# Gate pieces one per tile, and another engine order in the last tile of a gated SSD and short-convolution decoder layer

### What is the reference?

```python
mod = c @ w_mod + b_mod
shift, scale, gate = jnp.split(mod, 3, axis=-1)
u = layer_norm(x) * (1 + scale[:, None, :]) + shift[:, None, :]
proj = u @ w_in                       # z, xbc, dt, sc_b, sc_c, sc_x, sc_g
xbc = jax.nn.silu(causal_depthwise_conv(xbc, conv_ssm_w, conv_ssm_b))
...                                   # chunked scan of 8 groups of 4 heads: decay = exp(...), state, y
yg = yg * lax.rsqrt(jnp.mean(yg * yg, axis=-1, keepdims=True) + RMS_EPS)   # per group
y_a = y.astype(x.dtype) @ w_branch_a
y_b = (jax.nn.silu(sc_g) * sc_b * v) @ w_branch_b
g_a, g_b = jnp.split(jax.nn.sigmoid(u @ w_gate + b_gate), N_BRANCH, axis=-1)
mixed = (g_a * y_a + g_b * y_b) @ w_out
return layer_norm(DN_ALPHA * x + gate[:, None, :] * mixed, ln_g, ln_b)
```

### What was edited?

Gate pieces and the order of the last tile.

The nine gate pieces are added one in each of nine tiles; before, four tiles added two each and one tile added one. In the last tile group 6's square moves ahead of the transposition of its y, its root on GpSimd moves from behind the low part of unit ("WA", 13) to behind that of ("WA", 12), the decay of group 7 with its exponential moves from before "Q" to behind the last transposition "T", and the early cast of ("WA", 13) moves behind the activation of the last convolution. A cast now waits for the last unit that really used its ring slot: units that are multiplied whole have no high part. (The units of the last tile, in order: P 23; WA 12; four of GT 0; WA 13; then whole ones with WA 14 and WA 15 among them.)

```diff
-    gate_mods = {5: (0, 1), 8: (2, 3), 11: (4, 5), 14: (6, 7), 17: (8,)}
+    gate_mods = {5: (0,), 7: (1,), 8: (2,), 10: (3,), 11: (4,), 13: (5,), 14: (6,), 16: (7,), 17: (8,)}
...
     i, g = 3 * GROUPS - 1, GROUPS - 1
-    jobs += [("P", i), ("yT", g - 1), ("A", g), ("Q", i), ("tap", i), ("hi", ("WA", 2 * g - 1, 0)), ("conv", i),
-             ("rms", g - 1), ("T", i - 1), ("WA", 2 * g - 2), ("GT", 0), ("T", i), ("WA", 2 * g - 1),
+    jobs += [("P", i), ("rms", g - 1), ("yT", g - 1), ("Q", i), ("tap", i), ("conv", i), ("hi", ("WA", 2 * g - 1, 0)),
+             ("T", i - 1), ("WA", 2 * g - 2), ("GT", 0), ("T", i), ("A", g), ("WA", 2 * g - 1),
              ("state", g), ("WB", 0), ("y", g), ("WB", 1), ("yT", g), ("WB", 2), ("rms", g), ("WA", 2 * g), ("mix", 0),
...
+    def slot_before(n):
+
+        return max(m for m in range(n % RING, n, RING) if m not in whole_units)
...
                     if n >= RING:
-                        act.wait_ge(used, n - RING + 1)
+                        act.wait_ge(used, slot_before(n) + 1)
                     a_.copy(hi_unit(n), raw_unit(n)).then_inc(hi_done, 1)
...
             root_at = {unit[("WA", 2 * g)]: g for g in range(GROUPS - 2)}
-            root_at[unit[("WA", 2 * GROUPS - 3)]] = GROUPS - 2
+            root_at[unit[("WA", 2 * GROUPS - 4)]] = GROUPS - 2
             root_at[unit[("WA", 2 * GROUPS - 1)]] = GROUPS - 1
```

### Where does the old version spend its time?

How to read it: one execution, slowest core, us unless ns; L and a number is a source line. 1 busy time by engine, 2 the same in 40 slices (tenths; PEclk the granted TensorE clock), 3 DMA queues, 4 the chain that set the end, 5 groups by cost and what they waited for, 6 DMA issues and landing times.

```text
span 579.9 us, 7030 instructions; the slowest of 8 cores (565.3 to 579.9 us)
## 1 busy us (share of the span) xinstructions
PE 526.5 (91%) x2588; PEld 429.9 (74%) x2588; DVE 270.6 (47%) x401; ACT 237.1 (41%) x309; POOL 309.9 (53%) x425
## 2 busy tenths in 40 slices
PE   0358998999999999999988999999999999998984
PEld 0346767888888888888867888888788888886541
DVE  3789556531454155335435244644243416325324
ACT  0635848543244343634234234432633263353200
POOL 1455870567257746964673149416921585483401
PEclk9998998999999999999997999999999999999988
DMA  7996040384217533564272054314341333346770
GB/s 231 342 341 229 1 146 10 136 303 132 110 37 227 189 129 109 152 240 169 111 249 77 4 180 141 133 59 159 109 146 37 145 132 106 97 141 252 232 276 36
DMA packets 25187, 87.79 MB, mean 151 GB/s; under 512 B 2753, under 2 KB 3009, under 8 KB 24130
## 3 DMA queue, kind: packets, MB, share of 16 engines
q1 hardware_dynamic: 25154, 87.35, 44.5%
HBM read 86.81 MB, written 0.52 MB: 151 GB/s over the span
## 4 chain that ended last, share of the span: by engine, by line
PE 59%; DVE 11%; DMA 10%; POOL 9%; issue 5%; ACT 4%; SPq 1%; DVEq 0%; POOLq 0%; ACTq 0%
PE pair L1072 9%; PE pair L1074 9%; PE pair L1073 9%; PE ow L1224 7%; POOL w_lo L666 7%; DMA raw<-w_units 5%; DVE acc_m L759 4%; PE tb L1257 4%; PE ow L1072 4%; PE ow L1074 4%; PE ow L1073 4%; PE ow L1097 3%; DMA xt<-x 3%; PE tb L1214 3%; DVE cv L874 3%
## 5 line engine op out<-in xcount | busy, mean ns | idle before, releaser
L666 POOL TENSOR_TENSOR w_lo<-raw,w_hi 128x256 fp32r<-128x256 f32 x336 | 245.6, 766 | 195.9 <-ACT w_hi L509 195.9
L1072 PE MATMUL pair<-u,w_hi 128*128 128x512 f32 x384 | 155.4, 405 | 10.3 <-issue 7.9
L1074 PE MATMUL pair<-u,w_lo 128*128 128x512 f32 x384 | 151.9, 396 | 0.0
L1073 PE MATMUL pair<-u,w_hi 128*128 128x512 f32 x384 | 151.7, 395 | 0.0
L509 ACT CAST w_hi<-raw 128x1024 fp32r<-128x1024 f32 x85 | 86.6, 1044 | 63.3 <-DMA raw<-w_units 63.0
L874 DVE SCALAR_TENSOR_TENSOR cv<-pair,par,cv 128x1023 f32<-128x1023 f32 (+2 forms) x72 | 92.1, 1279 | 29.6 <-ACT cv L573 27.9
L1072 PEld LDWEIGHTS pair<-u,w_hi 128*128 128x128 f32 x384 | 73.4, 191 | 26.4 <-issue 12.2
L1074 PEld LDWEIGHTS pair<-u,w_lo 128*128 128x128 f32 x384 | 73.1, 190 | 15.8
L1073 PEld LDWEIGHTS pair<-u,w_hi 128*128 128x128 f32 x384 | 73.4, 191 | 14.4 <-issue 0.2
L901 DVE TENSOR_TENSOR xw<-tb,wdec 128x512 f32<-128x512 f32 x32 | 21.1, 687 | 101.6 <-PE tb L1214 101.5
L579 ACT ACTIVATE cv<-cv 128x1024 f32<-128x1024 f32 x24 | 25.5, 1061 | 81.8 <-DVE cv L874 81.7
(11 more groups left out here) (173 smaller groups left out, 602.0 us busy)
## 6 DMA issues: line engine op xcount, KB each, us to landing
raw<-w_units SPq DMA_DIRECT2D x92, 512.0 KB, 4.0
w_win<-w_windows SPq DMA_DIRECT2D x24, 512.0 KB, 5.2
w_sc<-w_mod SPq DMA_DIRECT2D x8, 1024.0 KB, 24.7
raw_tail<-w_units SPq DMA_DIRECT2D x12, 512.0 KB, 5.9
xt<-x SPq DMA_DIRECT2D x8, 512.0 KB, 13.8
wm<-w_mod_gate SPq DMA_DIRECT2D x8, 512.0 KB, 7.5
bg_row<-rows SPq DMA_DIRECT2D x3, 256.0 KB, 5.4
x_own<-x SPq DMA_DIRECT2D x1, 512.0 KB, 6.4
```

The source lines that it names most:

```text
L666: last = g_.tensor_tensor(lo_unit(n)[:, j, cs], raw_unit(n)[:, j, cs], hi_unit(n)[:, j, cs], ALU.subtract)
L1072: mm(bank, s_hi, m_hi, start=start, stop=False)
L1073: mm(bank, s_hi, m_lo, start=False, stop=False)
L1074: return mm(bank, s_lo, m_hi, start=False, stop=stop)
```

### What were the times without the change?

| | |
|---|---|
| time, median of 3 runs (lowest) | 577.35 us (577.08) |
| profiled execution: own time, span of slowest core | 581.86 us, 579.9 us (core 2) |
| spans of the 8 cores | 565.3 to 579.9 us |
| TensorE busy on core 2 | 526.5 us (91%) |
| GpSimd, VectorE, ScalarE busy on core 2 | 309.9, 270.6, 237.1 us |
| granted TensorE clock, core 2, from 304 to 314 us | 0.66 (10 us before 300: 1.00) |
| granted clock, from 300 to 310 us, cores 0, 1, 2, 3 | 0.83, 0.83, 0.77, 1.00 |
| granted clock, from 300 to 310 us, cores 4, 5, 6, 7 | 1.00, 0.76, 0.66, 1.00 |
| longest TensorE wait for the decay's exponential, cores 0 to 7 | 3.3, 3.9, 4.8, 1.8, 2.1, 3.1, 3.1, 3.1 us |

### What did the forecast say?

TensorE was taken to bound the kernel (526.5 of 579.9 us busy). The terms -6 + 2.8 + 1.5 gave -1.7 us on core 2, less on others; predicted 576.0 us, between 571.0 and 580.0.

### Did it help?

The kernel needs nearly the same time, 0.41% less.

| | before | after |
|---|---|---|
| median of 20 runs (lowest) | 577.5 us (576.02) | 575.39 us (573.68) |
| ratio to before, 95% interval | | 0.9959 [0.9947, 0.9971] |
| spans of the 8 cores in the profiled execution | 565.3 to 579.9 us | 562.7 to 572.2 us |

The kernel became 0.41% faster, about 2.4 us. The profile after is of core 2 again. First the lines of its page: the span, and busy time, share and instructions of TensorE, VectorE, ScalarE and GpSimd.

A forecast was written before the change was run, and what follows sets the result against it.

The forecast's parts named there:

- The gate pieces: Near 290 us: with one piece per tile the unit behind lands 3 to 4.5 us earlier; about 3.5 us of stall go.
- The clock that comes back: After TensorE's 4.8 us stall: clock averages 0.66 for 10 us, costing about 3.4 us on core 2; some 2.5 return.
- The last tile: Near 511 us GpSimd stops for the square, which stands behind a cast beginning at 515.57; GpSimd idles about 6.3 us.
- The size of that loss: Last tile: four microseconds lost against 2.5 regained, and the state products begin about 2.8 us later.
- The waits that the new order takes away in the last tile: Last convolution about 1 us earlier, VectorE's 3.06 us wait ended by the early root; some 2.5 us on TensorE.
- A slower clock in the last tile: Last tile: a slower clock may add 1.5 us.
- The sum: Whole kernel: -6 + 2.8 + 1.5, or -1.7 us on core 2, less on other cores.

### Why was the prediction right?

The forecast was 576.0 us (571 to 580), a gain of about 1.4 us as two larger effects against each other. The kernel took 575.39 us, 0.9959 [0.9947, 0.9971] of before. The main cause of the outcome: spreading the gate pieces alone gains about 4.7 us (573.4 us, ratio 0.9918 [0.9896, 0.9940]), and the new order of the last tile alone loses about 2.7 us (580.59 us, ratio 1.0046 [1.0027, 1.0066]). Both mechanisms were forecast; that the time came out so near was in part luck, as the last point shows.

- **The gate pieces: mechanism right, size not.** The step was that SyncE's queue waits for two gate additions in a row, that the weight unit behind it lands late, and that the decay's exponential of group 3 (near 300 us) and TensorE wait for it. TensorE waited 1.8 to 4.8 us there on the eight cores before and at most 0.8 us after. Adding pieces 4 and 5 one tile earlier, with both still loaded in a row ahead of the same unit, already gave 574.86 us, ratio 0.9945 [0.9927, 0.9962], so it is mainly the wait for the additions and less the bytes. The forecast was 6 us on core 2, stall and clock together, and less elsewhere. Core 2 gained 7.9 us between the two profiled executions (4.0 us from the exponential of group 2 to that of group 3, 3.9 us from there to the last prefix tile), the median core 4.6 us, and the kernel's time fell by 4.7.
- **The clock that comes back.** It was counted at some 2.5 us for core 2. Before, the granted clock from 300 to 310 us was 0.66 to 0.83 on five cores and 1.00 on three; after, 1.00 on all. On core 2 it was 0.50 (the lower level, 1.2 GHz) from 306 to 312 us, when TensorE went on after its wait of 4.8 us, and 1.00 (2.4 GHz) again from 314 us. From the exponential of group 3 to the last prefix tile the cores took 196.1 to 200.0 us before and 196.1 to 196.4 after, a median 1.9 us less; core 2, 3.9 us, more than was counted. The Trainium skill's page "TensorE: Matmul & The Clock Gate" (section "HAM oscillation — how this bites in real kernels") tells of matmuls that start again at the slow clock after a wait for data; this trace agrees on core 2, with 0.50 behind the wait of 4.8 us, and not on core 7, which kept 1.00 behind a wait of 3.1 us.
- **The last tile: mechanism right.** The step was that GpSimd stops at the root of group 6 for a square that stands, on ScalarE, behind a cast waiting for its load. GpSimd stood 4.7 to 5.5 us on every core (forecast: 6.3; on core 2 the cast began 3.3 us behind the low part of unit WA 12, not 4.6 as before), and TensorE waited 3.0 to 4.3 us for low parts of the gate units (GT 0), a wait it did not have. With the root moved only behind the third gate unit, everything else as in the change, GpSimd did not stop, and the kernel took 571.86 us, ratio 0.9900 [0.9877, 0.9923]. That shows the root's place as the cause. The Trainium skill's page "TensorE: Matmul & The Clock Gate" (section "Architectural detail: the array is 16× 32×32, not 1× 128×128") calls the queues of VectorE and ScalarE strictly first in, first out, and GpSimd's so for each of its cores; here two cast units lay ready from 499.2 us while GpSimd stood until 505.2 at the root, which agrees.
- **The size of that loss: near, but not by its own sum.** The forecast said that four microseconds are lost against 2.5 regained and that the state products begin 2.8 us later; four less 2.5 is 1.5, and no step gives the rest. From GpSimd's first mask product of group 7 (just ahead of the last prefix tile) to VectorE's copy of the last state the median core took 29.3 us before and 31.9 after, 2.6 us more. To the end of the kernel it was only 1.4 us more in these single executions, so how the 2.7 us of the kernel's time arise in full stays open.
- **The waits that the new order takes away in the last tile.** About 2.5 us were counted on TensorE, in part because the last convolution would start and end 1 us earlier. In the change it started 0.5 us earlier and its last step on ScalarE only 0.1 us (20.0 us behind that mask product, 20.1 before). With the root out of the way this step came at 17.6 us, and the stretch to the state copy was 27.6 us, 1.7 us shorter than before. So this gain was there to be had, but the stop of GpSimd took most of it; what it is worth in the kernel's time stays open, as 571.86 us and the 573.4 us of the gate pieces alone have overlapping intervals.
- **A slower clock in the last tile, 1.5 us, came on two cores only.** From 520 to 532 us the granted clock was 0.91 on core 2 and 0.90 on core 5, the two that ended last in the profiled execution, and 1.00 on the other six. An estimate from that is a loss of at most 1.1 us on core 2 (0.09 of 12 us). With the new order of the last tile alone it was 0.91 on core 1, which ended first, and 1.00 on all others, and that kernel lost 2.7 us all the same.
- **The sum.** As the kernel's time the two parts came to -4.7 and +2.7 us where -6 and +4.3 had been put: both too large, by 1.3 and 1.6 us, and the errors cancelled. For core 2, on which the sum was made, it failed: this core went from 579.9 to 572.2 us, 7.7 us where 1.7 were forecast. Its profiled execution before had been a long one (581.86 us by its own time, against a median of 577.35), with the longest wait of all cores on it.

### What carries over to other kernels?

A load that waits in an in-order queue delays all loads behind it: give the work that frees its buffer a place ahead of the moment when the queue arrives there, and spread such work rather than pair it. Before a small step (here a root of 0.7 us) is moved forward on one engine, look where its input stands on the other engine, and what that engine waits for there: the small step inherits this wait and passes it to all that stands behind it. A price read on the slowest core of one execution is the price on that core; what the kernel gains follows from all of them. Two unrelated edits in one change should be timed apart; here one hid more than half of what the change gives with the root in a better place (0.9959 against 0.9900).

### What was not expected of the hardware?

The same wait can cost one core its clock and leave another untouched. Before, TensorE of cores 5, 6 and 7 waited 3.1 us each for the decay's exponential of group 3; from 300 to 310 us their granted clocks were 0.76, 0.66 and 1.00, and from that exponential to the last prefix tile they took 198.9, 198.9 and 196.1 us. With the new order of the last tile alone, cores 1 and 6 waited 3.3 us each at the same place, and had 1.00 and 0.66, and 196.1 and 198.9 us. A short stall had thus a price of 0 or 2.8 us on top of itself; what decides between the two is not shown.
